# Two key heads in lockstep, and the low-rank product once in f32 in four column tiles

## The edit

- The weights of key heads 0 and 1 are packed together; both heads run in lockstep over each block of x.
- The low-rank product no longer runs with the blocks. It follows them, once, in f32 from the raw blocks: for each of the eight blocks four products of 256 columns, each into its own 32 rows of PSUM (32 weight columns, 16 of them zero). The sum of squares gets the same form, over three partial sums. x's raw blocks are held until it has read them; two more buffers are lent to the start.
- Row scales and low-rank rows are then 128x256 (four quarters over the partitions). A new step `RA` and `spread_scales` bring them to 128x1024 by products with matrices of 0 and 1, split in high and low.
- The first copy of x carries the parameters and half of block 0; the first slice of key weights (256 columns) goes on the other queue; the copy of the low-rank weights comes later.
- Key heads 0 and 1 leave PSUM together, after the scales; `SKV` reads `xg` instead of the own copy `xo`, which is made later.

```diff
+STEPS = [("K", 0), ("K", 1), ("SKV", 0, 0, 1), ("RA", 0), ("SKV", 0, 1, 2), ("Z", 0), ("SKV", 0, 2, 3),
+         ("SKV", 0, 3, 4), ("EX", 0), ("Z", 1), ("KA", 2),
...
+QUEUE = [("x", 0), ("w", 0), ("x", 1), ("x", 2), ("x", 3), ("w", 1), ("x", 4), ("x", 5), ("x", 6), ("x", 7)]
...
+                if QUEUE[n] == ("x", 0):
+                    sp.dma_start(cols_and_raw[:, 0:C_ALL + HALF], x_first).then_inc(x0_in, 16)
+                    sp.dma_start(raw_piece(n)[:, HALF:], x_second).then_inc(raw_in[raw_slot(n)], 16)
...
-                elif stream[before][0] == "x":
-                    wait_square(sp, stream[before][1])
-                    sp.wait_ge(x_lo, stream[before][1] + 1)
+                elif QUEUE[before][0] == "x":
+                    wait_square(sp, QUEUE[before][1])
+                    sp.wait_ge(alow_pe, QUEUE[before][1] + 1)
...
             for m in range(AHEAD, SPLIT_EARLY):
                 high(m)
 
-            act.wait_ge(alow_pe, 1)
-            act.wait_ge(x_sq, KB)
-            a.activation(q_tok[:], pair(0), ACT.Copy).then_inc(low_out, 1)
             act.wait_ge(rs_pe, 1)
-            a.activation(t_b[:], pair(4), ACT.Ln, bias=eps[:], scale=1.0 / D_MODEL).then_inc(rs_ln, 1)
+            a.activation(t_b[:, 0:QUARTER], ps[:, 5, 0:QUARTER], ACT.Ln, bias=eps[:], scale=1.0 / D_MODEL).then_inc(rs_ln, 1)
             act.wait_ge(rs_ln, 1)
-            a.activation(t_a[:], t_b[:], ACT.Exp, scale=-0.5).then_inc(rs_exp, 1)
...
+            a.activation(rs_q, t_b[:, 0:QUARTER], ACT.Exp, scale=-0.5).then_inc(rs_exp, 1)
+            a.activation(rs_2, t_b[:, 0:QUARTER], ACT.Exp, scale=-1.0).then_inc(rs_exp, 1)
+            act.wait_ge(alow_mul, 1)
+            a.activation(a_split[:, 0], a_q, ACT.Copy).then_inc(alow_hi, 1)
...
-            def low_rank(k, part):
-
-                cut = wa_both[:, k].rearrange("p w s r -> p (w s r)")
-                done, half = ((x_hi, x_hi_half), (x_lo, x_lo_half))[part]
-                for g in range(2):
-                    c = slice(g * HALF, (g + 1) * HALF)
-                    pe.wait_ge(half if k < HALVED and g == 0 else done, k + 1)
-                    ins = t_.matmul(ps[:, g, :], cut, xg[part][:, k, c], start=k == 0 and part == 0,
-                                    stop=k == KB - 1 and part == 1)
-                if k == KB - 1 and part == 1:
+            def low_rank():
+
+                pe.wait_ge(wa_set, 1)
+                pe.wait_ge(rows_zero, 1)
+                for k in range(KB):
+                    cut = wa_norm[:, k].rearrange("p s r -> p (s r)")
+                    for j in range(4):
+                        ins = t_.matmul(ps[32 * j:32 * j + 32, 4, 0:QUARTER], cut,
+                                        raw_piece(x_at(k))[:, j * QUARTER:(j + 1) * QUARTER],
+                                        start=k == 0, stop=k == KB - 1)
                     ins.then_inc(alow_pe, 1)
 
             def squares():
 
-                pe.wait_ge(x_add, KB - 1)
-                for g in range(2):
-                    ins = t_.matmul(ps[:, 4 + g, :], ones[:], x_sqs[:, 0, g * HALF:(g + 1) * HALF], start=True, stop=True)
+                for i, adds in ((0, 3), (4, 5), (7, 0)):
+                    if adds:
+                        pe.wait_ge(x_add, adds)
+                    else:
+                        pe.wait_ge(x_sq, KB)
+                    for j in range(4):
+                        ins = t_.matmul(ps[32 * j:32 * j + 32, 5, 0:QUARTER], ones[:, 0:32],
+                                        x_sqs[:, i, j * QUARTER:(j + 1) * QUARTER], start=i == 0, stop=i == KB - 1)
                 ins.then_inc(rs_pe, 1)
...
+            def spread(j, cuts, x):
+
+                o = ps[:, 4 + j // 2, j % 2 * QUARTER:(j % 2 + 1) * QUARTER]
+                for e in range(2):
+                    ins = t_.matmul(o, spreads[:, j, cuts[e] * 32:cuts[e] * 32 + P], x[:, e], start=e == 0, stop=e == 1)
+                return ins
...
+            def two_keys(k, w_part, x_part, g):
+
+                done, half = ((x_hi, x_hi_half), (x_lo, x_lo_half))[x_part]
+                pe.wait_ge(half if k < HALVED and g == 0 else done, k + 1)
+                for h in range(2):
+                    w = weights(k // 4, 2 * (k % 4) + h, P)[w_part]
                     ins = t_.matmul(ps[:, k_banks(h) + g, :], w, xg[x_part][:, k, g * HALF:(g + 1) * HALF],
                                     start=k == 0 and w_part == 0 and x_part == 0, stop=k == KB - 1 and x_part == 1)
                 return ins
 
             for k in range(KB):
-                low_rank(k, 0)
...
+                two_keys(k, 0, 0, 0)
+                if k < 2:
+                    pe.wait_ge(w0_lo, k + 1)
+                two_keys(k, 1, 0, 0)
+                two_keys(k, 0, 0, 1)
+                two_keys(k, 1, 0, 1)
+                two_keys(k, 0, 1, 0)
+                ins = two_keys(k, 0, 1, 1)
+                if k % 4 == 3:
+                    ins.then_inc(piece_done, 1)
+            low_rank()
+            squares()
...
+                elif name == "RA":
+                    rs_columns()
+                    pe.wait_ge(alow_hi, 1)
+                    pe.wait_ge(alow_lo, 1)
+                    pe.wait_ge(rows_set, 2)
+                    pe.wait_ge(rows_zero, 3)
+                    for j in (2, 3):
+                        ins = spread(j, (0, 1), a_split)
+                    ins.then_inc(alow_rep, 1)
+                    pe.wait_ge(rscol_done, 1)
+                    for j in (0, 1):
+                        ins = spread(j, (0, 1), a_split)
+                    ins.then_inc(alow_rep, 1)
```

More of the change, by code:

```diff
@@ L134, in after @@
     return KB + FIRST[step] + takes(step) + AHEAD
-X_BEFORE = 1
 HALVED = 2
+QUEUE = [("x", 0), ("w", 0), ("x", 1), ("x", 2), ("x", 3), ("w", 1), ("x", 4), ("x", 5), ("x", 6), ("x", 7)]
+QUEUE += [("w", _m) for _m in range(2, PIECES)]
 def x_at(k):
-    return k if k < X_BEFORE else k + 1
+    return QUEUE.index(("x", k))
 def w_at(m):
-    return X_BEFORE if m == 0 else m + KB
+    return QUEUE.index(("w", m)) if m < 2 else m + KB
 LIVES = {"raw": ("w_raw", 0, RAWS, 0, KB + PIECES),
-           "early_q": ("q_tok", 0, 1, 0, KB), "early_kv": ("kv_tok", 0, 1, 0, KB),
+           "early_q": ("q_tok", 0, 1, 0, KB + 1), "early_kv": ("kv_tok", 0, 1, 0, KB + 1),
+           "early_dec": ("dec", 0, 1, 0, KB + 1), "early_low": ("low_room", 0, 1, 0, KB + 1),
            "gates": ("w_gates", 0, 3, after(("K", 3)), KB + FIRST[("GG", 1, 0, 4)]),
@@ L201, in hi_ahead @@
     whole = len(step) == 2 or step[3] == 4
-    if step in (("SKV", 0, 0, 1), ("Z", 0), ("SKV", 0, 1, 3), ("EX", 0), ("Z", 1)):
+    if step[0] in ("SKV", "RA") and step[-1] != 4 or step in (("Z", 0), ("EX", 0), ("Z", 1)):
         return AHEAD - 1
@@ L292, in program @@
         with ExitStack() as region:
+            sb("hold_a3", [P, a_floats + GLA_HEADS * DK], F32, region)
+            low_room = sb("low_room", [P, PIECE], F32, region)
+        with ExitStack() as region:
             sb("hold_a2", [P, a_floats], F32, region)
@@ L340, in program @@
         sink = cols[:, C_SINK:C_SINK + SWA_HEADS]
+        rs_q, a_q, rs_2 = [t_e[:, 1, i * QUARTER:(i + 1) * QUARTER] for i in range(3)]
         ps = ctx.enter_context(nc.psum_tensor("ps", [P, 8, HALF], F32))
@@ L512, in _ @@
             g.memset(ones[:], 1.0).then_inc(const_set, 1)
+            zero = spreads[:].rearrange("p j (g r) -> p j g r", r=32)
+            g.memset(wa_norm[:, :, 1], 0.0).then_inc(rows_zero, 1)
+            for e in (1, 3):
+                g.memset(zero[:, :, e].bitcast(F32), 0.0).then_inc(rows_zero, 1)
             pool.wait_ge(z_pe, GLA_HEADS)
@@ L548, in _ @@
                                  scale=cols[:, C_MIX + k:C_MIX + k + 1]).then_inc(x_hi_half, 1)
+                if k == 0:
+                    act.wait_ge(w0_in, 16)
+                    first_high(0).then_inc(w0_hi, 1)
+                    wait_raw(act, x_at(0))
                 a.activation(xg[0][:, k, c], raw_piece(x_at(k))[:, c], ACT.Copy,
                              scale=cols[:, C_MIX + k:C_MIX + k + 1]).then_inc(x_hi, 1)
-                for j in squares_after.get(k, ()):
-                    square(j)
+                if k >= 1:
+                    square(k - 1)
@@ L553, in _ @@
             act.dma_start(wa2_raw[:], wa2).then_inc(wa2_in, 16)
             act.dma_start(const[:], consts).then_inc(const_in, 16)
[L555 to L560, removed]
-            high(2)
+            square(KB - 1)
+            high(2)
+            act.wait_ge(wga_in, 32)
+            eye_q = eye[:].rearrange("p (j r) -> p j r", r=32).unsqueeze(2)
@@ L635, in _ @@
                     decays(i)
+                elif name == "RA":
+                    act.wait_ge(alow_rep, 1)
+                    a.activation(a_low[:, HALF:], ps[:, 5, :], ACT.Copy).then_inc(alow_done, 1)
+                    act.wait_ge(rsx_rep, 1)
+                    a.activation(rs_x[:, HALF:], ps[:, 5, :], ACT.Copy).then_inc(rsx_done, 1)
```

(108 more changed lines are left out.)

190 lines of the change are left out of this document (94 added, 96 removed).

## The program it belongs to

```python
D_MODEL, SEQ, GLA_HEADS, GLA_DK, GLA_RANK, GLA_TAU = 1024, 1024, 4, 128, 16, 16.0

def rmsnorm(x, g):
    return x * lax.rsqrt(jnp.mean(x * x, axis=-1, keepdims=True) + EPS) * g

hn = rmsnorm(h, norm_mix)                       # h = x, 1024 x 1024 f32
proj = hn @ w_in
(gq, gk, gv, gg, ga, sq, sk, sv, gate_a, gate_b) = jnp.split(proj, split_at, axis=-1)
...
log_alpha = log_sigmoid(ga @ w_alpha2 + b_alpha) / GLA_TAU      # 1024 x 512
cum = jnp.cumsum(log_alpha.reshape(kshape), axis=2)
q_dec, k_dec = qf * exp(cum), kf * exp(-cum)
k_to_end = kf * exp(total[:, :, None] - cum)
...
h = h + merged @ w_out
h = h + relu(rmsnorm(h) @ w_up)**2 @ w_down
```

## Where the time went without the edit

| what | value |
|---|---|
| timed runs | 337.62 and 358.71 us, median 348.17 |
| profiled execution, its own time | 337.66 us |
| its span, slowest core (all: 334.8 to 335.9) | 335.9 us |
| PE busy | 330.2 us (98%), 1604 matmul records |
| weight loads / DVE / ACT busy | 271.8 / 276.6 / 246.5 us |
| granted TensorE clock | 1.00 (0.999 on one core) |
| HBM read | 82.40 MB, 247 GB/s over the span |
| chain of waits that ended last | PE 90%, DVE 6%, DMA 2%, issue 1% |

### Its profile

The page is one execution under the profiler, slowest core; times in us unless marked ns, Lnnn a source line. Parts: engine busy times, 40 slices in busy tenths (PEclk is TensorE's granted clock), DMA queues, the critical chain, the costliest instruction groups (busy, mean ns, idle before and its releaser), DMA issues.

```text
span 335.9 us, 4378 instructions; the slowest of 8 cores (334.8 to 335.9 us)
## 1 busy us (share of the span) xinstructions
PE 330.2 (98%) x1604; PEld 271.8 (81%) x1604; DVE 276.6 (82%) x325; ACT 246.5 (73%) x331; POOL 1.0 (0%) x7
## 2 busy tenths in 40 slices
PE   7999999999999999999999999999999999999996
PEld 6788788887888888889888876887788888888885
DVE  2889979888996584567949977989999998898894
ACT  3989579957965464623969989786899888788880
POOL 0000000000000000000000000000000000000000
PEclk9999999999999999999999999999999999999999
DMA  6998704352999746759679999999999999999601
GB/s 206 302 278 287 222 31 127 125 153 65 284 304 280 254 162 188 196 176 280 229 231 294 339 321 340 326 328 315 340 310 336 345 324 348 311 332 312 244 3 62
DMA packets 23781, 83.21 MB, mean 248 GB/s; under 512 B 2768, under 2 KB 3152, under 8 KB 23760
## 3 DMA queue, kind: packets, MB, share of 16 engines
q1 hardware_dynamic: 22896, 81.47, 76.1%
q10 hardware_dynamic: 864, 1.46, 1.4%
HBM read 82.40 MB, written 0.52 MB: 247 GB/s over the span
## 4 chain that ended last, share of the span: by engine, by line
PE 90%; DVE 6%; DMA 2%; issue 1%; ACT 0%; SPq 0%; DVEq 0%
PE ps L1042 26%; PE ps L1044 26%; PE ps L1043 26%; PE ps L1103 3%; DVE w_lo L764 2%; PE ps L1072 2%; DMA wa_raw<-wga 2%; PE ps L1302 1%; PE ps L1292 1%; PE ps L1325 1%; PE ps L1187 1%; DVE t_e L848 1%; PE ps L1144 1%; PE ps L1274 1%; PE ps L1272 1%
## 5 line engine op out<-in xcount | busy, mean ns | idle before, releaser
L525 ACT ACTIVATE w_hi<-w_raw 128x1024 fp32r<-128x1024 f32 (+1 forms) x62 | 63.7, 1044 | 15.8 <-PE ps L1044 14.0
L764 DVE TENSOR_TENSOR w_lo<-w_raw,w_hi 128x1024 fp32r<-128x1024 f32 (+1 forms) x62 | 72.1, 1204 | 3.3 <-ACT w_hi L525 3.3
L525 ACT ACTIVATE w_hi<-w_more 128x1024 fp32r<-128x1024 f32 x42 | 43.8, 1058 | 8.0 <-PE ps L1044 7.8
L764 DVE TENSOR_TENSOR w_lo<-w_more,w_hi 128x1024 fp32r<-128x1024 f32 x42 | 49.4, 1216 | 0.2 <-ACT w_hi L525 0.2
L764 DVE TENSOR_TENSOR w_lo<-w_gt,w_hi 128x1024 fp32r<-128x1024 f32 x32 | 38.0, 1217 | 1.3 <-ACT w_hi L525 1.1
L1042 PE MATMUL ps<-w_hi,xo_hi 128*128 128x512 f32 x96 | 38.5, 401 | 0.0
L525 ACT ACTIVATE w_hi<-w_gt 128x1024 fp32r<-128x1024 f32 x32 | 33.4, 1060 | 5.9 <-PE ps L1044 5.8
L1044 PE MATMUL ps<-w_hi,xo_lo 128*128 128x512 f32 x96 | 37.4, 390 | 0.0
L1043 PE MATMUL ps<-w_lo,xo_hi 128*128 128x512 f32 x96 | 37.4, 390 | 0.0
L1042 PE MATMUL ps<-w_hi,act_h_hi 128*128 128x512 f32 x64 | 25.9, 405 | 0.0
L1042 PE MATMUL ps<-w_hi,act_u_hi 128*128 128x512 f32 (+1 forms) x68 | 25.8, 380 | 0.0
(11 more groups left out here) (224 smaller groups left out, 696.9 us busy)
## 6 DMA issues: line engine op xcount, KB each, us to landing
w_raw<-wt SPq DMA_DIRECT2D x56, 512.0 KB, 7.8
w_more<-wt SPq DMA_DIRECT2D x42, 512.0 KB, 18.4
w_gt<-wt SPq DMA_DIRECT2D x32, 512.0 KB, 18.0
w_gates<-wt SPq DMA_DIRECT2D x9, 512.0 KB, 4.7
w_raw<-xt SPq DMA_DIRECT2D x6, 512.0 KB, 8.5
w_raw<-xh SPq DMA_DIRECT2D x6, 448.0 KB, 6.1
w_gates<-xh SPq DMA_DIRECT2D x2, 448.0 KB, 8.2
w_raw<-wt SPq DMA_DIRECT2D x2, 256.0 KB, 7.5
```

Source lines behind the costliest of these rows:

```text
L525: a.activation(w_hi[:, m % SLOTS, 0:size], raw_piece(n, size), ACT.Copy).then_inc(hi_done, 1)
L764: v.tensor_tensor(w_lo[:, s, 0:size], raw_piece(w_at(m), size), w_hi[:, s, 0:size].bitcast(F32), ALU.subtract).then_inc(lo_done, 1)
```

## Measured

The kernel now needs 1.2% more time.

The changed kernel takes 342.12 us (median of 7 runs), the kernel before, run beside it, 337.66 us (6 runs). The ratio is 1.0122, 95% interval [1.0104, 1.014]: 1.2% slower, about 4 us, where 335.0 us had been forecast, within 332.5 to 338.5. Executions in which cores of one die ran at a lower clock throughout are left out of all ratios, though not of these medians.

A forecast was written before the change was run, and what follows sets the result against it. TensorE was taken as the bound; from 337.6 us, start -2.0, removed -8.9, added +8.0, new wait +0.5, later stages +0.2 and less stutter about -0.4 gave near 335.0 us, range 332.5 to 338.5.

The forecast's parts named there:

- the 8.9 us forecast: TensorE time removed: 32 low-rank products, 7.2 us, and two sums of squares of 1.72 us, together 8.9 us.
- 6.2 had been forecast: TensorE time added by the f32 products in four column tiles: 4.5 us for low-rank, 1.7 us for the squares.
- tiles that do not overlap: Strongest opposite case: at 256 columns, low-rank costs 14 us, squares 5.3, kernel about 348; slower by over 2% given 0.07.
- 1.8 had been forecast: Spreading step on TensorE: 16 products of 256 columns in the reduced format at 0.11 us each, 1.8 us added.
- the later stages move with their beginning: After the first decay product, later stages were to shift with it, less perhaps 0.2 us.
- the start, forecast as 2 us gained: First TensorE product near 6 us instead of 7.76, from one early copy of parameters and half a block; about 2 us gained.
- products in lockstep that stutter less: Key heads 0 and 1 on TensorE: products in lockstep no longer stutter, about 0.4 us gained.
- the wait for the row scales, forecast as 0.5 us: Late second weight piece's rounding keeps ScalarE and VectorE from the row scales until about 36 us; 0.5 us TensorE idle.
- The landing of the second piece: Second weight piece, asked for only near 28 us: 6.4 us to landing, less with the queue empty.
- The first decay product, forecast near 42 us: First decay product on TensorE, at 42.80 us before, was to come near 42.
- the forecast's own sum: Terms added to the undisturbed 337.6 us: -2.0 - 8.9 + 8.0 + 0.5 = -2.4, plus 0.2, less about 0.4.

## Afterwards

### Why the forecast was wrong

**What was right.** The change takes 9.0 us of TensorE time away, near the 8.9 us forecast (32 low-rank products of 0.227 us and two sums of squares of 1.72 us), and puts low-rank and squares back in 4.9 us (3.48 + 1.41; 6.2 had been forecast), as four column tiles of 32 do overlap at 256 columns. "Tiles operate independently", says the page "TensorEngine Tiling (Array Packing)" of the Trainium skill (Key Properties), and the trace agrees: four products took 0.43 us together. The way in which the forecast could fail, tiles that do not overlap, did not occur. Spreading rows and scales over the columns costs 2.0 us: 8.0 us from the own keys to the first decay product on the cores of the run that had no wait there, less 24 products of 0.227 us and 0.5 us for the row-scale columns; 1.8 had been forecast. That the later stages move with their beginning was right too: 284.0 us from key head 2 to the end before, 284.2 us after.

**The step that failed: the start, forecast as 2 us gained, with the first product near 6 us.** On the slowest core it is 1.7 us lost. The key heads alone cost 96 products of 0.227 us, 21.75 us, and end at 32.18 us, so they began in effect at 10.4 us; before, 128 products and the squares, 30.7 us, ended at 39.42 us, in effect from 8.7 us. One reason is read from the traces and was not tested by itself: before, the low-rank product needed only x and its small weights, began at 7.76 us and kept TensorE at work until the first key product at 9.43 us; now nothing runs until a block and key weights are both there, which on the slowest core was at 8.57 us, after 2.40 us of idle. The other: TensorE's granted clock then fell from 2.4 to 1.2 GHz for some 5 us, which cost about 1.7 us. With 24 warming products instead of 12 the clock stayed at 1.00 there on every core, but the kernel still took 342.24 us. The forecast knew no such fall, since the kernel before shows clock 1.00 in every slice. On cores where the first product did come near 6 us it gained nothing either: where more warming products put the first product 2.9 us later on one core, the key heads ended only 0.1 us later than on the same core of the changed kernel. The forecast also counted 0.4 us for products in lockstep that stutter less. On the slowest core some 0.2 us of stutter is left beside the lower clock, where it was about 1 us before, but on the four cores that began at 5.8 to 6.5 us it was 1.6 to 2.9 us, so their heads ended hardly earlier for the early start.

**The term that was mis-sized: the wait for the row scales, forecast as 0.5 us.** The mechanism was named rightly: x's raw buffers are held until the low-rank product, so two weight pieces are asked for late, and their splitting stands ahead of the scales on ScalarE and VectorE. The landing of the second piece was not the miss (6.14 us, where 6.4 had been read before). Three other things were. The low-rank product began at 32.2 us on the slowest core and at 29.5 us on the earliest, not near 28, since the key heads ended late. From there it took 9.2 us, not 8, until VectorE was free for the scaled rows (41.3 us, not near 36). And the TensorE work that covers this time, low-rank product and squares, lasted 4.9 us and not 6.2, so that cheaper products made the wait longer. The lower clock behind the wait was in no term. On the slowest core the stretch from the own keys to the first decay product took 12.2 us where 8.0 are needed: 1.9 us of wait for the scales, 0.6 us around the small products behind it, and about 1.7 us of the same lower clock. Together with 2.0 us of spreading that is more than the 4.1 us (8.97 less 4.89) of saved products. The first decay product, forecast near 42 us, came at 49.2; the forecast's own sum would have put it near 43.1, as it began at 42.80 before, 2.4 us were to be gained, and 12 window products of 0.227 us more now stand in front of it.

The ledger for the slowest core: start +1.7, products -4.1, spreading with its surroundings +1.9, waits and lower clock ahead of the first decay product +4.1, together +3.6; key head 2 begins 3.7 us later and the span is 3.9 us longer. That the low-rank product and the squares cost 1.3 us less than forecast hid a part of the two misses.

**What the runs settle.** The main cause is the splitting of two late weight pieces on ScalarE and VectorE in front of the scale chain (Ln, Exp, scaled low-rank rows) that TensorE waits for, with the fall of the clock behind that wait. With the splitting moved into gaps further on, and nothing else changed, the stretch took 8.0 us on every core and the kernel went from 1.0122 to 1.0057 times the kernel before, half of the loss. On the slowest core key head 2 then began 1.2 us later than before, not 3.7; but the edit also brings waits for VectorE between 55 and 61 us, and its stretch from key head 2 to the end is 1.6 us longer. What is left ahead of key head 2 is the start: three of the eight cores of that run had waited for their first data and fallen to the lower clock, with spans of 336.5 to 338.8 us beside 334.6 to 335.0 us for the others. With 12 more warming products no core fell, key head 2 began at 51.3 us on the latest core (51.9 before), and the slowest ended at 337.0 us; this was one execution of 339.08 us and has no interval. Putting the first copies back in their old order instead, though not in their old sizes, did not help (1.0108): the half block was there by 4.4 us everywhere, the key weights at up to 10.7 us, and why they came so late is open. Not tried: splits placed so that the later waits do not appear, and a low-rank product that again starts on the first block of x.

### What to carry to other kernels

Before taking work away from a saturated engine, look at what that work was bridging: the removed low-rank products were the only ones that could run before the key weights came, and the raw buffers of x were now held until the low-rank product at 32 us and delayed the next loads. Put the short chain that the bottleneck waits for ahead of splits that are needed later, on every engine that takes part in it, and look again, since a wait removed at one place can stand whole at the next (with the splits moved directly behind the chain, a wait of 0.6 to 1.8 us became one of 2.2 us, and moved into later gaps they brought 1.6 us elsewhere). For a kernel on eight cores look at the spread of the cores: the slowest one sets the time, and a gain on a lucky core (334.2 us in one run, while another took 340.4) is worth nothing.

### What was not expected of the hardware

- Idle stretches of 2.1 to 2.8 us after the warming products were followed by a fall to 1.2 GHz on cores 1, 3, 4 and 7 of the changed kernel; with 0.74 us of idle on core 0 there was none. Ahead of the spreading, 1.25 us on core 0 and 0.65 us on core 5 were followed by a fall, 1.01 us on core 2 was not. With the first copies in their old order 2.90 us of idle on core 0 was not followed by one either. So one idle stretch alone does not tell whether the clock falls.
- The first copy landed at very different times on the cores of one execution: the block that ScalarE waits for was there between 4.7 and 7.2 us in the changed kernel (288 KB, with 128 KB of weights on a second queue at the same moment), between 3.6 and 4.4 us with 256 KB and only 32 KB of parameters on that queue, and between 4.3 and 6.4 us in the kernel before, with 512 KB and 20 KB.
- A group of four f32 products of 256 columns in four column tiles, with their weight loads, takes 0.43 us, 0.054 us per record.
